# Hybrid attention layer: the adaLN gate row formed in the last stage instead of the third dilated stage

## The chip, the cores and the metric

One core of a Trainium2 chip runs the whole kernel. The metric is the device time of one execution in microseconds, the median of several; lower is better. Engines are TensorE (PE, with its weight loads PEld), VectorE (DVE), ScalarE (ACT), GpSimd (POOL) and SyncE (SP), which issues the transfers.

## The reference

One layer of a bidirectional encoder, batch 1, sequence 512, width 1024, all in float32:

```
mod = silu(c) @ w_ada + b_ada                 # c: (1, 1024), w_ada: (1024, 3072)
shift, scale, gate = split(mod, 3)
h = rms_norm(x, norm_pre) * (1 + scale) + shift
qa, ka, va, za, qd, kd, vd, zd, gm = split(h @ w_in)
ya = merge of 3 dilated window attentions (dilation 1, 4, 16), * silu(za)
yd = differential attention, rms_norm'd,                       * silu(zd)
ga, gb = split(sigmoid(gm), 2)
y = (ga * (ya @ w_proj_a) + gb * (yd @ w_proj_b)) @ w_out
out = x + gate[:, None] * rms_norm(y, norm_post)
```

The change concerns `gate`, a row of 1024 numbers that only the last line uses.

## The kernel before

Every float32 product is made of three faster passes over a high and a low part of each operand (`_hi`, `_lo`): hi x hi, hi x lo, lo x hi. ACT rounds an operand to its high part, DVE or POOL subtract to get the low part.

**Ticks.** `plan()` writes the order out by hand in 200 ticks. A tile of the projection `h @ w_in` (128 output channels by 512 positions) is 24 matmuls of 512 columns over two ticks, in one of four banks of `proj`; `v`, `a` tiles take one tick. Each engine's program is a loop over the ticks, and an engine waits at semaphores in that order; nothing overtakes on an engine's own queue. Stages 0 to 5 are the window attentions (12 ticks each: 0, 12, 24, 36, 48, 60; the attention steps of a stage run one stage after its projection), stages 6 to 9 the differential heads (from tick 72), and from tick 144 the last stage makes the gates and output projections: ga0, gb0, ga1, gb1 (tiles 84 to 91, ticks 144 to 159), a0, a1 (160 to 163), b0, b1 (tiles 96 to 99, ticks 164 to 171), ga2, gb2, ga3, gb3 (tiles 100 to 107, ticks 172 to 187), a2, a3, b2, b3 (188 to 199). Then come the products with `w_out`. The "third dilated stage" of the title is ticks 36 to 47: attention steps of stage 2 beside the projection tiles of stage 3. Ticks 48 to 59 and 60 to 71 have the same tiles and as many steps.

**Weights.** SP loads weights by halves of 512 KB into three raw buffers, three halves ahead of their cut; it waits for the cut that frees a buffer (L621). ACT makes w_hi (L907), POOL w_lo in four slices (L787), one block of weights ahead of its use; TensorE waits for each slice (L1731's products).

**Attention step.** Scores (TensorE), maxima and for diff heads a join (DVE), exponentials (ACT), transposes into the one bank `turned` (L1622), at_hi (ACT, L1049), at_lo (DVE, L1369), then the products with v into `sums` (L1654, L1656), which wait for at_lo. Before that bank is filled again, `turn_bank` makes TensorE wait for its reader.

**Last stage.** A tile's bank is left by ACT's tanh for ga/gb (L1023), after which DVE halves (L1323). For a and b DVE multiplies bank by gate (L1328), and for b adds both branches (L1332); ACT rounds that to g_hi (L1122), POOL makes g_lo (L866). TensorE's next use of a bank waits for the tanh, or the multiplication, of the tile four before.

**Gate row.** Only partition-wise work forms it. w_ada's last third is eight pieces of 128 x 1024; DVE adds them, each scaled by its silu(c) column, into `gate_row` (L1485 first, then L1488), so that a partition holds a part of the sum over c. TensorE multiplies by a matrix of ones (`gate_sum`, L1684), which adds over the partitions and gives every partition the whole row, in two halves of 512, in the bank `turned`. DVE adds b_ada (L1516) and multiplies by norm_post (L1520), both broadcast by SP into `za`. The pieces lie in `zd`, which is free until the first zd tile. The final part uses gate_row in L1543.

Of the kernel before, what the change touches and what calls it, by code (L numbers as in the profile page):

```python
# [28 lines left out]
D = 1024  # L29
S = 512  # L30
KT = D // P
NT = S // P
# [116 lines left out]
def build(nc, x, c, positions, w_ada, b_ada, norm_pre, w_in, lambda_q1, lambda_k1, lambda_q2,  # L149
# [5 lines left out]
    def by_tick(items, at):  # L155
        found = {}
        for i in items:
            found.setdefault(at(i), []).append(i)
        return lambda t: found.get(t, [])
# [17 lines left out]
    mix_at = by_tick(range(NT), lambda tt: mix_tick[tt])  # L177
    mix_turn_at = by_tick(range(NT), lambda tt: free_turn(mix_tick[tt] + 4))
    vt_at = by_tick([t for t in tiles if t.kind == "vt"], lambda t: free_turn(t.last + (1 if t.j else 2)))
    G_TICK = 36  # L180
    N_CH = 4
    gate_row_at = by_tick(range(2), lambda i: G_TICK + KT + 1 + i)
    ya_split_tick = T0[10] + 4
    LAST_TICK = max(END, max(s.pv for s in steps) + 5)


# [28 lines left out]
    turned_no = {}  # L215
# [67 lines left out]
    with ExitStack() as ctx:  # L283
# [3 lines left out]
        def sem(name):  # L287
            return ctx.enter_context(nc.semaphore(name))
# [111 lines left out]
        ada_loaded = [[sem(f"ada_loaded{ch}_{i}") for i in range(KT)] for ch in range(N_CH)]  # L400
        raw_loaded = [sem(f"raw_loaded{i}") for i in range(RAW)]
        first_loaded = [sem(f"first_loaded{i}") for i in range(RAW)]
        piece_loaded = [sem(f"piece_loaded{i}") for i in range(4)]
        gate_rows_loaded = sem("gate_rows_loaded")
        first_swapped = [sem(f"first_swapped{i}") for i in range(2)]
        trig_stored = sem("trig_stored")
# [133 lines left out]
        pos, angle, turns, complement = [merged[:, i * P:(i + 1) * P] for i in range(4)]  # L540
        trig = mstat[:].rearrange("p a b -> p (a b)").rearrange("p (a n) -> p a n", a=3)
        lam_in = rows_in[:, 4, 0:4 * HD].rearrange("p (i e) -> p i e", i=4)

        def turn_place(k):

# [63 lines left out]
        def _(sp):  # L609
# [79 lines left out]
            for t in range(8, LAST_TICK + 1):  # L689
                for half in prep_at(t):  # L690
                    if next_half < len(halves):
                        load_half(next_half)
                        next_half += 1
                for tile in tiles_done(t):
                    if tile.kind in "qk":
                        swap_heads(tile)
                for s in pv_at(t):
                    if s.last and s.head == 3:
                        store_rows(s.stage)

                if t == G_TICK - 1:
                    sp.wait_ge(rope_done, 4)
                    for kk in range(4):
                        sp.dma_start(zd[:, 2 * kk:2 * kk + 2, :].rearrange("p a s -> p (a s)"),
                                     w_ada_rows[:, kk, 2 * D:3 * D]).then_inc(piece_loaded[kk], 16)
                    za_rows = za[:].rearrange("p (r a) s -> p r (a s)", r=2)
                    sp.dma_start(za_rows[:, 0, :], b_ada[0, 2 * D:3 * D].partition_broadcast(P)).then_inc(gate_rows_loaded, 16)
                    sp.dma_start(za_rows[:, 1, :], norm_post[0].partition_broadcast(P)).then_inc(gate_rows_loaded, 16)
                if G_TICK <= t < G_TICK + 4:
                    kk = t - G_TICK  # L710
                    sp.wait_ge(piece_added, kk + 1)
                    sp.dma_start(zd[:, 2 * kk:2 * kk + 2, :].rearrange("p a s -> p (a s)"),
                                 w_ada_rows[:, kk + 4, 2 * D:3 * D]).then_inc(piece_loaded[kk], 16)
                for tt in mix_at(t + 2):
                    sp.wait_ge(rows_stored, ROWS_STORED)
                    if tt:
                        sp.wait_ge(merged_done, tt)
                    else:
                        for i in range(NT):
                            sp.dma_start(mix_in[:, i, :, :], scratch[:, i * P:(i + 1) * P, 4 * HD:OW].rearrange("n p f -> p n f")).then_inc(mix_in_loaded, 16)  # L720
                    sp.dma_start(rows_in[:], scratch[:, tt * P:(tt + 1) * P, :].rearrange("n p f -> p n f")).then_inc(rows_in_loaded, 16)
# [159 lines left out]
        def _(act):  # L881
# [101 lines left out]
            def leave_bank(tile):  # L983

                bank = proj[:, tile.u % 4, :]
                if tile.kind in "qk":
                    rope_copy(tile)
                    return
                if tile.kind in "ab":
                    return  # L990
                act.wait_ge(proj_done, tile.u + 1)
                if tile.kind == "vt":
                    n = vt_no[tile.u]
                    if n >= 2:
                        act.wait_ge(t_filled, turned_no["vt", vt_tiles[n - 2].u] + 1)
                    nc.scalar.activation(head_sums[:, tile.j, :].rearrange("p (c i) -> p c i", c=4),
                                         bank.rearrange("p (i c) -> p c i", c=4), ACT.Copy).then_inc(vt_copied, 1)
                elif tile.kind == "v":
                    if tile.which >= 2:
                        act.wait_ge(pv_done, last_step[tile.which - 2] + 1)  # L1000
                    dst = stage_mem(tile.which)["v"]
                    if tile.which == 0:
                        if tile.j % 2:
                            nc.scalar.activation(dst[:, tile.j - 1:tile.j + 1, 0, :], first_v(tile.j // 2), ACT.Copy).then_inc(v_hi_done, 2)
                    else:
                        nc.scalar.activation(dst[:, tile.j, 0, :], bank[:, 0:BW], ACT.Copy).then_inc(v_hi_done, 1)
                elif tile.kind == "zd":
                    if tile.u == min(t.u for t in tiles if t.kind == "zd"):
                        act.wait_ge(piece_added, KT)
                    nc.scalar.activation(zd[:, 2 * tile.which + tile.j, :], bank, ACT.Tanh, scale=0.5).then_inc(tanh_done, 1)  # L1010
                elif tile.kind == "za":
                    if tile.which == 0 and tile.j == 0:
                        act.wait_ge(gate_row_done, 1)
                    nc.scalar.activation(za[:, 2 * tile.which + tile.j, :], bank, ACT.Tanh, scale=0.5).then_inc(tanh_done, 1)
                else:
                    slot = gates[:, tile.which % 2, 2 * (tile.kind == "gb") + tile.j, :]
                    if tile.which < 2:
                        act.wait_ge(pv_done, last_step[STAGES - 2] + 1)
                        act.wait_ge(rope_lo_done, mults_of[STAGES - 1] + 1)
                        act.wait_ge(t_read, turned_no["ya", NT - 1] + 1)  # L1020
                    else:
                        act.wait_ge(g_lo_done, 2 * (tile.which - 2) + 2)
                    nc.scalar.activation(slot, bank, ACT.Tanh, scale=0.5).then_inc(tanh_done, 1)  # L1023
# [55 lines left out]
            for t in range(8, LAST_TICK + 1):  # L1079
# [35 lines left out]
                for tile in tiles_done(t):  # L1115
                    if tile.kind == "b":
                        n = 2 * tile.which + tile.j
                        act.wait_ge(ab_mixed, B_MIXED[n])
                        if n == 0:
                            act.wait_ge(pv_done, len(steps))  # L1120
                            act.wait_ge(t_read, len(turned_no))
                        nc.scalar.activation(g_hi[:, n, :], gates[:, tile.which % 2, tile.j, :], ACT.Copy).then_inc(g_hi_done, 1)  # L1122
            for tt in range(NT):
                for n_h, i in enumerate((1, 0)):
                    act.wait_ge(y_done, 2 * tt + n_h + 1)
                    if tt or n_h:
                        act.wait_ge(out_squares, 2 * tt + n_h)
                    nc.scalar.activation(za[:, i, :], proj[:, 2 * (tt % 2) + i, :], ACT.Square,
                                         accum_out=st[:, 24 + 2 * tt + i:25 + 2 * tt + i]).then_inc(out_squares, 1)
# [3 lines left out]
        def _(dve):  # L1133
# [320 lines left out]
            for t in range(8, LAST_TICK + 1):  # L1454
# [22 lines left out]
                        rope_add(tile)  # L1477
                for s in scale_at(t):
                    scale_head(s)
                if G_TICK <= t < G_TICK + KT:  # L1480
                    kk = t - G_TICK
                    dve.wait_ge(piece_loaded[kk % 4], 16 * (kk // 4 + 1))
                    piece = zd[:, 2 * (kk % 4):2 * (kk % 4) + 2, :].rearrange("p a s -> p (a s)")
                    if kk == 0:
                        ts_(gate_row[:], piece, silu_c[:, 1, 0:1], None, ALU.mult).then_inc(piece_added, 1)  # L1485
                    else:
                        dve.wait_ge(piece_added, kk)
                        stt(out=gate_row[:], in0=piece, scalar=silu_c[:, 1, kk:kk + 1], in1=gate_row[:],  # L1488
                            op0=ALU.mult, op1=ALU.add).then_inc(piece_added, 1)
# [406 lines left out]
```

## Time and profile before

| | |
|---|---|
| time of three runs | 837.82, 837.94, 839.5 us; median 837.94 |
| span of the profiled execution | 835.3 us, first to last instruction (its own full time is not listed; 2.6 us less than the median) |
| TensorE busy | 791.2 us, 95% |
| VectorE, ScalarE, GpSimd busy | 462.2, 360.6, 464.1 us |
| mean granted TensorE clock | 0.979 of full |
| moved by DMA | 95.39 MB, 114 GB/s mean |

Busy time counts overlapping matmuls once. The chain of work that ended last is mostly TensorE's (67% of the span), the largest line in it being the projection's L1731 (48%).

### The profile page before, as it was taken

How to read it: one execution, taken by the hardware profiler on the slowest of the kernel's cores; microseconds unless marked ns; L12 is line 12 of the kernel's file. 1: busy time of each engine (PE TensorE's matmuls, PEld its weight loads, DVE VectorE, ACT ScalarE, POOL GpSimd, SP SyncE). 2: the span in 40 equal slices, each digit the busy share in tenths (PEclk: the TensorE clock that was granted, in tenths of full speed). 3: DMA queues.
4: the chain of work that ended last, by engine and by line, in shares of the span. 5: the costliest groups of instructions: out<-in, count | busy, mean ns of one | idle time of the engine just before them, and what ended most of it. 6: DMA issues, size and time to landing. Idle time of an engine off the chain costs nothing.

```text
span 835.3 us, 12656 instructions
## 1 busy us (share of the span) xinstructions
PE 791.2 (95%) x4590; PEld 663.8 (79%) x4590; DVE 462.2 (55%) x715; ACT 360.6 (43%) x777; POOL 464.1 (56%) x616
## 2 busy tenths in 40 slices
PE   3989899998899999999979998998999999999997
PEld 2867798887688888888768787777887778888897
DVE  5855653647646363334686597678666653113632
ACT  6455445533354544434434545455466442323310
POOL 4742545546566573458485586779266276637200
PEclk9889999998999999999989999999999999999999
DMA  9943323385233333243522332243112123324431
GB/s 320 338 141 110 109 73 95 96 284 158 92 97 93 120 101 102 85 143 102 145 75 77 99 92 90 77 123 95 51 63 70 46 75 102 102 76 144 159 102 51
DMA packets 87076, 95.39 MB, mean 114 GB/s; under 512 B 9405, under 2 KB 78310, under 8 KB 87014
## 3 DMA queue, kind: packets, MB, share of 16 engines
q1 hardware_dynamic: 86944, 94.56, 36.6%
q8 instruction: 37, 0.61, 0.3%
q14 instruction: 25, 0.20, 0.1%
q10 hardware_dynamic: 70, 0.02, 0.0%
HBM read 78.53 MB, written 5.54 MB: 101 GB/s over the span
## 4 chain that ended last, share of the span: by engine, by line
PE 67%; DVE 14%; issue 7%; ACT 4%; POOL 3%; DMA 3%; SPq 2%; DVEq 0%; POOLq 0%; ACTq 0%
PE proj L1731 48%; PE proj L1850 4%; PE sums L1654 3%; PE turned L1622 2%; DVE dstat L1346 2%; POOL w_lo L787 2%; PE score L1604 2%; PE score L1570 2%; PE proj L1780 2%; PE sums L1656 2%; ACT probs L1031 2%; DMA rope_s<-rope_x 1%; DVE dstat L1362 1%; DVE at_lo L1369 1%; ACT junk L1063 1%
## 5 line engine op out<-in xcount | busy, mean ns | idle before, releaser
L787 POOL TENSOR_TENSOR w_lo<-raw,w_hi 128x256 fp32r<-128x256 f32 x376 | 299.7, 829 | 209.3 <-ACT w_hi L907 209.3
L1731 PE MATMUL proj<-h_hi,w_hi 128*128 128x512 f32 x560 | 231.5, 413 | 0.0
L1731 PE MATMUL proj<-h_hi,w_lo 128*128 128x512 f32 x560 | 221.6, 396 | 0.0
L1731 PE MATMUL proj<-h_lo,w_hi 128*128 128x512 f32 x560 | 220.1, 393 | 0.0
L1731 PEld LDWEIGHTS proj<-h_hi,w_hi 128*128 128x128 f32 x560 | 106.6, 190 | 30.3 <-issue 8.9
L1731 PEld LDWEIGHTS proj<-h_hi,w_lo 128*128 128x128 f32 x560 | 106.2, 190 | 24.0
L1731 PEld LDWEIGHTS proj<-h_lo,w_hi 128*128 128x128 f32 x560 | 106.9, 191 | 19.9 <-issue 0.5
L907 ACT ACTIVATE w_hi<-raw 128x1024 fp32r<-128x1024 f32 x96 | 100.3, 1054 | 10.4 <-PE proj L1731 7.7
L815 POOL TENSOR_TENSOR rope_x<-rope_x,cos_t 128x512 f32<-128x512 f32 x36 | 56.8, 1579 | 74.0 <-DMA rope_s<-rope_x 73.9
L1369 DVE TENSOR_TENSOR at_lo<-turned,at_hi 128x512 fp32r<-128x512 f32 x64 | 44.0, 688 | 59.7 <-ACT at_hi L1049 59.1
L1031 ACT ACTIVATE probs<-score,dstat 128x512 f32<-128x512 f32 x64 | 43.5, 685 | 59.5 <-DVE dstat L1346 59.5
L1654 PE MATMUL sums<-v,at_hi 128*128 128x128 f32 (+1 forms) x256 | 61.8, 311 | 7.1 <-DVE at_lo L1369 7.1
L1656 PE MATMUL sums<-v,at_lo 128*128 128x64 f32 (+1 forms) x256 | 58.0, 235 | 0.0
L1654 PEld LDWEIGHTS sums<-v,at_hi 128*128 128x128 f32 x256 | 49.0, 192 | 10.4 <-DVE at_lo L1369 8.8
L1039 ACT ACTIVATE probs<-score,rows_out 128x128 f32<-128x128 f32 (+1 forms) x96 | 37.3, 409 | 42.9 <-DVE rows_out L1353 36.0
L1282 DVE TENSOR_TENSOR rope_s<-rope_s,sin_t 128x512 f32<-128x512 f32 x36 | 37.1, 1032 | 29.1 <-DMA rope_s<-rope_x 29.1
L1656 PEld LDWEIGHTS sums<-v,at_lo 128*128 128x128 f32 x256 | 49.5, 193 | 1.9
L1049 ACT ACTIVATE at_hi<-turned 128x512 fp32r<-128x512 f32 x64 | 38.1, 596 | 26.3 <-PE turned L1622 25.9
L1622 PE MATMUL turned<-ident,probs 128*128 128x128 f32 x256 | 38.8, 274 | 10.4 <-DVE za L1448 6.5
L1731 PE MATMUL proj<-w_hi,h_hi 128*128 128x256 f32 x160 | 47.3, 295 | 0.0
L1622 PEld LDWEIGHTS turned<-ident,probs 128*128 128x128 f32 x256 | 30.5, 139 | 20.2 <-DVE za L1448 7.6
L1731 PE MATMUL proj<-w_hi,h_lo 128*128 128x256 f32 x160 | 46.0, 287 | 0.0
(284 smaller groups left out, 1517.0 us busy)
## 6 DMA issues: line engine op xcount, KB each, us to landing
raw<-in_w_in SPq DMA_DIRECT2D x85, 512.0 KB, 3.6
rope_s<-rope_x SPq DMA_DIRECT2D x144, 64.0 KB, 2.1
ada<-in_w_ada SPq DMA_DIRECT2D x24, 256.0 KB, 7.1
zd<-in_w_ada SPq DMA_DIRECT2D x8, 512.0 KB, 6.1
raw<-in_w_proj_b SPq DMA_DIRECT2D x8, 512.0 KB, 3.4
raw<-in_w_out SPq DMA_DIRECT2D x8, 512.0 KB, 3.5
rows_in<-window_rows SPq DMA_DIRECT2D x4, 792.0 KB, 5.0
window_rows<-rows_out SPq DMA_DIRECT2D x4, 528.0 KB, 3.7
```

Source lines behind the costliest of these rows:

```text
L787: nc.gpsimd.tensor_tensor(lo[:, k, :], raw_place(n)[:, k, :], hi.bitcast(F32)[:, k, :], ALU.subtract).then_inc(w_lo_done, 1)
L815: nc.gpsimd.tensor_tensor(at, at, cos_t[:], ALU.mult).then_inc(rope_cos_done, 1)
L907: nc.scalar.activation(w_place(half)[0], raw_place(n), ACT.Copy).then_inc(w_hi_done, 1)
L1031: ins = nc.scalar.activation(probs[:, s.s % 2, i, :], score[:, i, :], ACT.Exp, bias=dstat[:, s.s % 2, i:i + 1], accum_out=den0(s) if i == ...
L1039: ins = nc.scalar.activation(probs[:, s.s % 2, 0, i * w:(i + 1) * w], score[:, s.s % 2, i * w:(i + 1) * w], ACT.Exp, bias=rows_out[:, qt, ...
L1049: nc.scalar.activation(at_hi[:, s.s % 2, :], turned[:], ACT.Copy).then_inc(t_hi_done, 1)
L1282: tt_(other, other, sin_t[:], ALU.mult).then_inc(rope_sin_done, 1)
L1369: tt_(at_lo[:, s.s % 2, :], turned[:], at_hi[:, s.s % 2, :].bitcast(F32), ALU.subtract).then_inc(t_read, 1)
L1622: ins = nc.tensor.transpose(turned[:, m * P:(m + 1) * P], probs[:, s.s % 2, 0, m * P:(m + 1) * P], ident[:])
L1654: mm(both, hi[:, col:col + P], v[:, kt, :, col0:col0 + width], start=first, stop=False, skip_group_check=True)
L1656: ins = mm(sums[:, to:to + width], lo[:, col:col + P], v[:, kt, 0, col0:col0 + width], start=False, stop=last, skip_group_check=True)
L1731: ins = mm(dst, left, right, start=k == 0 and n == 0, stop=k == nk - 1 and n == 2, skip_group_check=tile.b == 2)
```

## The change

The gate row's work is moved from ticks 36 to 46 to ticks 165 to 184. A piece is added every second tick (166, 168, ... 180) instead of every tick (36 to 43), the two products with ones stand at ticks 182 and 184 instead of 45 and 46. The pieces pass through two places, the upper half of `zd`, instead of four: SP loads two at tick 165, once all eight heads' low parts are cut from `zd` (yd_lo_done), and the others as each piece is added. b_ada and norm_post go into `za` after its low parts are cut (ya_lo_done). ACT no longer waits at the first zd and za tile, but waits for the finished row ahead of the last part, where it writes into `za`.

```diff
-    G_TICK = 36
     N_CH = 4
-    gate_row_at = by_tick(range(2), lambda i: G_TICK + KT + 1 + i)
     ya_split_tick = T0[10] + 4
+    G_TICK = T0[10] + 22
+    piece_at = by_tick(range(KT), lambda kk: G_TICK + 2 * kk)
+    gate_row_at = by_tick(range(2), lambda i: G_TICK + 2 * KT + 2 * i)
...
+        def piece_place(kk):
+
+            at = 4 + 2 * (kk % 2)
+            return zd[:, at:at + 2, :].rearrange("p a s -> p (a s)")
...
                 if t == G_TICK - 1:
-                    sp.wait_ge(rope_done, 4)
-                    for kk in range(4):
-                        sp.dma_start(zd[:, 2 * kk:2 * kk + 2, :].rearrange("p a s -> p (a s)"),
-                                     w_ada_rows[:, kk, 2 * D:3 * D]).then_inc(piece_loaded[kk], 16)
+                    sp.wait_ge(yd_lo_done, KT)
+                    for kk in range(2):
+                        sp.dma_start(piece_place(kk), w_ada_rows[:, kk, 2 * D:3 * D]).then_inc(piece_loaded[kk], 16)
+                    sp.wait_ge(ya_lo_done, NT)
                     za_rows = za[:].rearrange("p (r a) s -> p r (a s)", r=2)
                     sp.dma_start(za_rows[:, 0, :], b_ada[0, 2 * D:3 * D].partition_broadcast(P)).then_inc(gate_rows_loaded, 16)
                     sp.dma_start(za_rows[:, 1, :], norm_post[0].partition_broadcast(P)).then_inc(gate_rows_loaded, 16)
-                if G_TICK <= t < G_TICK + 4:
-                    kk = t - G_TICK
-                    sp.wait_ge(piece_added, kk + 1)
-                    sp.dma_start(zd[:, 2 * kk:2 * kk + 2, :].rearrange("p a s -> p (a s)"),
-                                 w_ada_rows[:, kk + 4, 2 * D:3 * D]).then_inc(piece_loaded[kk], 16)
+                for kk in piece_at(t):
+                    if kk + 2 < KT:
+                        sp.wait_ge(piece_added, kk + 1)
+                        sp.dma_start(piece_place(kk), w_ada_rows[:, kk + 2, 2 * D:3 * D]).then_inc(piece_loaded[kk % 2], 16)
...
                 elif tile.kind == "zd":
-                    if tile.u == min(t.u for t in tiles if t.kind == "zd"):
-                        act.wait_ge(piece_added, KT)
...
                 elif tile.kind == "za":
-                    if tile.which == 0 and tile.j == 0:
-                        act.wait_ge(gate_row_done, 1)
...
+            act.wait_ge(gate_row_done, 1)
             for tt in range(NT):
...
-                if G_TICK <= t < G_TICK + KT:
-                    kk = t - G_TICK
-                    dve.wait_ge(piece_loaded[kk % 4], 16 * (kk // 4 + 1))
-                    piece = zd[:, 2 * (kk % 4):2 * (kk % 4) + 2, :].rearrange("p a s -> p (a s)")
+                for kk in piece_at(t):
+                    dve.wait_ge(piece_loaded[kk % 2], 16 * (kk // 2 + 1))
+                    piece = piece_place(kk)
```

Besides, `piece_loaded` has two semaphores instead of four, and ACT's wait before the first g_hi asks for the reads of the turned bank up to the first gate sum only.

## Rows read from the trace of the kernel before

**Rows 1.** the page: busy time by engine, TensorE's granted clock in 40 slices
```profile
PE 791.2 (95%) x4590; PEld 663.8 (79%) x4590; DVE 462.2 (55%) x715; ACT 360.6 (43%) x777; POOL 464.1 (56%) x616
...
PEclk9889999998999999999989999999999999999999
```

**Rows 2.** largest wait of TensorE, whole span, then in 187.99:228.20: total us, times, longest
```profile
PE sums L1654 <- DVE at_lo L1369: 7.1, 3, 3.2
...
PE sums L1654 <- DVE at_lo L1369: 4.1, 2, 3.2
```

**Rows 3.** timeline of ACT: last of seven bank readings that TensorE released
```profile
315.45 0.60 ACT L996 ACTIVATE head_sums<-proj 128x512 f32<-128x512 f32 x1 [3.13 <-PE proj L1731]
```

**Rows 4.** stretches: length, busy PE, PEld, DVE, ACT, POOL (instructions), clock, DMA share, GB/s
```profile
173.57:187.99 14.42, 14.42 (x95) 12.17 (x93) 6.77 (x8) 7.59 (x23) 6.91 (x8) 1.00 0.99 356
187.99:228.20 40.21, 34.59 (x176) 27.46 (x174) 26.93 (x28) 12.97 (x32) 25.16 (x20) 0.92 0.40 117
228.20:243.07 14.87, 14.69 (x95) 12.44 (x95) 5.47 (x9) 7.68 (x24) 6.46 (x9) 1.00 0.38 125
243.07:272.05 28.98, 28.98 (x174) 24.60 (x173) 17.89 (x20) 12.97 (x32) 20.05 (x20) 1.00 0.33 94
272.05:286.47 14.42, 14.42 (x95) 12.17 (x93) 4.05 (x6) 7.58 (x24) 6.39 (x9) 1.00 0.44 144
```

**Rows 5.** timeline of the third dilated stage, then L1488's durations (ns min/median/max)
```profile
193.13 6.00 POOL L787 TENSOR_TENSOR w_lo<-raw,w_hi 128x256 fp32r<-128x256 f32 x4
...
195.65 1.70 DVE L1488 SCALAR_TENSOR_TENSOR gate_row<-zd,silu_c,gate_row 128x1024 f32<-128x1024 f32 x1
...
197.27 0.68 DVE L1369 TENSOR_TENSOR at_lo<-turned,at_hi 128x512 fp32r<-128x512 f32 x1
...
198.01 0.33 PE L1654 MATMUL sums<-v,at_hi 128*128 128x128 f32 x1 [3.21 <-DVE at_lo L1369]
...
219.76 1.13 PE L1684 MATMUL turned<-gate_row,ones 128*128 128x512 f32 x2 [1.46 <-DVE at_lo L1369]
...
220.96 0.39 PE L1731 MATMUL proj<-h_lo,w_hi 128*128 128x512 f32 x1
...
L1488 DVE SCALAR_TENSOR_TENSOR gate_row<-zd,silu_c,gate_row x7: 1359/1719/2321, 181.0 to 211.0; 128x1024 f32<-128x1024 f32 x7
```

**Rows 6.** a finer stretch of the same stage
```profile
198.00:206.00 8.00, 7.99 (x48) 6.96 (x49) 7.92 (x8) 2.69 (x16) 7.32 (x6) 0.57 0.21 66
```

**Rows 7.** one stretch of the last stage
```profile
700.71:749.86 49.15, 49.15 (x217) 40.55 (x216) 9.47 (x11) 12.09 (x16) 27.17 (x36) 1.00 0.31 97
```

**Rows 8.** timelines of SP, DVE, ACT, POOL, TensorE around ticks 165 to 172
```profile
692.68 0.37 SPq L621 DMA_DIRECT2D raw<-in_w_in  x1
...
695.09 0.69 DVE L1328 TENSOR_TENSOR gates<-proj,gates 128x512 f32<-128x512 f32 x1 [3.73 <-PE proj L1731]
...
696.54 0.63 ACT L1122 ACTIVATE g_hi<-gates 128x512 fp32r<-128x512 f32 x1 [4.51 <-DVE gates L1332]
697.08 2.00 ACT L907 ACTIVATE w_hi<-raw 128x1024 fp32r<-128x1024 f32 x2
...
698.20 2.83 POOL L787 TENSOR_TENSOR w_lo<-raw,w_hi 128x256 fp32r<-128x256 f32 x4 [4.29 <-ACT w_hi L907]
700.99 1.29 POOL L866 TENSOR_TENSOR g_lo<-gates,g_hi 128x512 fp32r<-128x512 f32 x1
...
706.13 0.39 PE L1731 MATMUL proj<-h_hi,w_hi 128*128 128x512 f32 x1
```

**Rows 9.** first piece: SP and DVE timelines, then the page's issues and stretch's landings
```profile
173.04 2.69 SPq L704 DMA_DIRECT2D zd<-in_w_ada  x4
...
178.57 0.75 DVE L1485 TENSOR_SCALAR gate_row<-zd,silu_c 128x1024 f32<-128x1024 f32 x1 [3.17 <-DMA zd<-in_w_ada]
...
za<-in_norm_post SPq DMA_DIRECT2D x1, 512.0 KB, 8.7
...
raw<-in_w_in SPq DMA_DIRECT2D x85, 512.0 KB, 3.6
```

More of the change, by code:

```diff
@@ L402, in build @@
         first_loaded = [sem(f"first_loaded{i}") for i in range(RAW)]
-        piece_loaded = [sem(f"piece_loaded{i}") for i in range(4)]
+        piece_loaded = [sem(f"piece_loaded{i}") for i in range(2)]
         gate_rows_loaded = sem("gate_rows_loaded")
@@ L1120, in _ @@
                             act.wait_ge(pv_done, len(steps))
-                            act.wait_ge(t_read, len(turned_no))
+                            act.wait_ge(t_read, turned_no["gate", 0])
                         nc.scalar.activation(g_hi[:, n, :], gates[:, tile.which % 2, tile.j, :], ACT.Copy).then_inc(g_hi_done, 1)
+            act.wait_ge(gate_row_done, 1)
             for tt in range(NT):
```

## The prediction

> **What bounds the kernel now.** I read the page first: busy times by engine and the clock line [rows 1]. TensorE is busy 791.2 us, 95% of the span, and no other engine above 56%, so only what delays or lengthens TensorE's stream counts. Away from the start the clock line has two slices below 9, and the tenth (188 to 209 us) lies inside the stage that holds the gate row. Next the waits of TensorE alone [rows 2]: the largest sum is 7.1 us, of the sums' products (L1654) for DVE's at_lo (L1369), and 4.1 of it, with the longest wait, 3.2, falls inside that stage.
>
> Then I compared stages. The stages at ticks 36, 48 and 60 issue the same work per tick: four attention steps beside two q, two k and two transposed v tiles. ACT's reading of a bank, where TensorE released it, marks the same point in each; the last of seven such times is in [rows 3]. They cut the stretch in six, of which [rows 4] shows five. The first parts (4 ticks) last 14.42, 14.87 and 14.42 us. The rest (8 ticks) last 40.21 and 28.98, and the third stage's, 286.47 to 315.45, again 28.98. So the stage with the gate row is 11.23 us over its peers, and the next one is 0.45 us over at its start, where the last DVE passes of the gate row fall. Sum: **11.68 us** that this kernel spends because the gate row is there. I take the difference as the main term, since it holds effects of every kind.
>
> What it is made of [rows 5]: DVE's 128x1024 additions (L1488) take 1.36 to 2.32 us each. At 195.65 one starts, and at_lo, queued behind it on DVE, runs only at 197.27; TensorE's products wait for it 3.21 us, until 198.01. From 198 to 206 the granted clock is 0.57 on the mean [rows 6], a mixture of 1.2 and 2.4 GHz: 8 x 2 x 0.43 = 6.9 us at the lower level, 3.4 us lost. Waits are 4.1 in two ahead of L1654 [rows 2] and 1.46 ahead of the ones products, 5.6 in all, as 40.21 - 34.59 busy says too [rows 4]. The ones products themselves: from 219.76 to the second projection matmul behind them, 220.96, is 1.20 us. A projection matmul's spacing is 49.15 / 217 = 0.23 [rows 7], so 0.97 for one of the two sums, 1.9 for both. 5.6 + 3.4 + 1.9 = 10.9 of 11.23; the last 0.3 I can't place.
>
> The Trainium skill, "TensorE: Matmul & The Clock Gate", under "What's actually happening", says that the array's clock gate throttles after low activity and that sustained activity lifts it. The trace agrees: the lower level follows the 3.21 us wait.
>
> **The change part by part.** Removed from ticks 35 to 46: the L1485 pass (0.75 us [rows 9]), seven L1488 passes and four short passes (L1516, L1520) on DVE; the two ones products on TensorE; ten transfers of 512 KB on SP's queue, whose burst put the first part at a DMA share of 0.99 [rows 4]; and SP's waits for piece_added, behind which the rope swaps stood in its order. The stage should then run as its peers, 28.98 instead of 40.21, and the next one's start 14.42 instead of 14.87. Bounds: not less than the items found, 10.9. Not more than 11.7: the first part can't shrink, for a peer without the burst needs the same 14.42. **-11.7** (-10.9 to -11.7).
>
> Removed waits on ACT, before the first zd and za tile: by the order of ticks (46 against 73 and later) they were satisfied when reached. The semaphores fewer, the other count at the first g_hi (all earlier reads of that bank are over by then) and the new wait for gate_row_done (tick 184 against the end of tick 199): 0 each. If the last cover were gone, ACT's first squares would wait as long as the row is late.
>
> Added on TensorE: the two ones products at ticks 182 and 184. There the stream has no gap, 49.15 busy of 49.15 us, at clock 1.00 [rows 7], so they are paid in full: **+1.9** (up to 2.3, twice the busy time of 1.13 in [rows 5]). Their own waits: piece 7 is added at tick 180, two ticks (5.4 us) ahead, and the bank is free.
>
> Added on DVE: a pass every second tick, that is every 24 x 0.2265 = 5.4 us, where DVE is busy 9.47 of 49.15 us [rows 7]. 0.75 + 7 x 1.36 to 2.32 = 10 to 17 us fit into the 40 idle. At tick 182 DVE reads the first sum and then, by the program, waits for the second: some 5 us, behind which one gate's halving (L1323) stands. Who waits for that is the mixing of an `a` tile, after tick 188; the bank itself is given back by ACT's tanh. 0.
>
> Added on SP: at tick 165, behind its raw load of 692.68 [rows 8], two pieces and two broadcasts, 2 MB. Its wait for yd_lo is over, since tile 96, which uses all of yd_lo, ends before the mixing of tile 97 at 695.09. The next raw load waits for a POOL cut until 698.20 + 2.83 = 701.03 anyway, and the loads run three halves ahead: 0. Each later piece is 512 KB in 5.4 us, where the DMA share is 0.31 [rows 7].
>
> The tight place is the first piece [rows 8]. DVE waits for it at tick 166. Behind it on DVE is the mixing of tile 97 (695.09 before); behind that, on ACT, its g_hi (696.54) and then the w_hi cut of ga2 (697.08); behind that POOL's w_lo slices, g_lo, and the next half's slices. TensorE wants the first slice at 706.13 and the second half's first at 706.13 + 12 x 0.2265 = 708.85. Landing: a raw load alone takes 3.6 us, and the first piece of the old burst, issued at 173.04, kept DVE until 178.57, 5.5 us [rows 9]. So 693.1 + 3.6 to 5.5 = 696.7 to 698.6. Add 0.75 (the pass), 1.45 (695.09 to 696.54), 0.54 (to 697.08) and 1.12 (to 698.20): POOL starts at 700.6 to 702.5. Then 2.83 for four slices, 1.29 for g_lo and 0.71 for the next slice: 705.4 to 707.3 if DVE leaves POOL alone. Beside the L1488 passes four slices took 6.00 us instead of 2.83 [rows 5]; that is 3.2 more at most, 708.6 to 710.5. Against 708.85 this is a wait of 0 to 1.7 us; I take 0, being nearer to half of the surcharge than to all of it, and allow **0 to +1.7**. A wait of that size left the clock alone in the old stage: the 0.08 missing in 40.21 us [rows 4] is already 6.4 us at the lower level, all in [rows 6]. If the cover were gone, it costs one for one.
>
> The Trainium skill speaks against the change at this place: "GPSIMD Engine Reference", "Key points", says that GpSimd shares its SBUF interfaces with VectorE and contends with DVE instructions that have two SBUF inputs, as L1488 has. The trace agrees (6.00 against 2.83 for four slices). By the rule the sum would be the one with the wait, by the rows' milder end the one without; both are in the range.
>
> Sum on the execution's own span: -11.7 + 1.9 = -9.8. The span is 835.3 us, the median of the runs 837.94, 2.6 above; the page gives no time outside the span and the change touches none. So 825.5 for the span and **828.2 us** for the median.
>
> **The rivals.**
> A, a short stall in the last stage: the wait at ga2 comes out at 1 to 1.7 us, or its double with a second one at gb2. For: a margin near zero. Against: it takes the late landing and the full surcharge together. 829.2 to 831.5.
> B, part of the old stage's wait stays, since at_lo was late by the DMA burst's effect on the rope swaps and not by the additions, or since this stage follows another kind of stage. The 3.21 and its 3.4 of clock stay: 828.2 + 6.6 = 834.8. Against: the peers have the same swaps and lose nothing, and the first part equals its peer even under the burst.
> C, no gain: the last stage pays all 11.23 instead of 1.9, 837.5. Against: DVE is under 20% busy there [rows 7] and no attention step hangs on it.
> D, slower: the w_lo chain of ga2 is so late that TensorE waits 3.2 us at tile 100 and then loses 3.4 by the clock, and the same at gb2: 2 x 6.6 = 13.2, so 828.2 + 13.2 = 841.4. It decides from a POOL start over 9 us late, that is from a first piece landing after 704, 11 us after issue. For: one broadcast of the old burst took 8.7 us to land [rows 9]. Against: it was the last of six, here the pieces are first.
>
> **How the numbers follow.** Forecast 0.66, with 827.2 to 829.1 as its own range (the bounds of the two main terms and 0.1% of spread), A 0.18, B 0.07, C 0.05, D 0.04. The range of 8 in 10 takes in A: 827.0 to 831.5. A measurement of this kernel tells about 0.2% (1.7 us) from no change, so faster is below 836.3: forecast, A, B and a little of C, 0.92. Same is most of C, 0.05, and slower 0.03.
>
> **What would show it.** Right: no TensorE wait between 188 and 220 us and clock 1.00 there; 28.98 us for the old stage's second part and 14.42 for the next one's first; L1684 near tick 182 with some 1.2 us to the second projection matmul; an L1488 pass about every 5.4 us in the last stage. Wrong: a TensorE wait or a lower clock near the first ga2 tile, or a remainder over 28.98 in the old stage.

## The result, and the profile after

The changed kernel takes 826.16 us (median of 4 runs, 821.98 to 828.88) against 838.72 (4 runs, 837.82 to 844.86), a ratio of 0.9856 with an interval of 0.982 to 0.9893. The kernel is faster, as forecast, and the forecast's own ratio, 828.2 / 837.94 = 0.9884, lies inside the interval, but the median lies 0.84 us below the range of 827.0 to 831.5. Measured again (after_again, below) the ratio was 0.9891, 0.9866 to 0.9915, with a median of 828.53.

The profiled execution of the changed kernel is the slowest of the four: 828.88 us, 827.0 of them its span (the time between its first and last instruction). The page, as in [rows 1]:

```profile
span 827.0 us, 12655 instructions
...
PE 790.5 (96%) x4590; PEld 663.9 (80%) x4590; DVE 456.8 (55%) x715; ACT 360.1 (44%) x777; POOL 465.8 (56%) x616
...
PEclk9989999999999999999999999999999999999999
```

The stretches between the same seven bank readings as in [rows 4], for the old stage and the one behind it:

```profile
174.79:189.21 14.42, 14.42 (x95) 12.17 (x93) 4.06 (x6) 7.57 (x23) 6.35 (x9) 1.00 0.39 116
189.21:218.19 28.98, 28.98 (x174) 24.60 (x173) 16.61 (x20) 12.95 (x31) 20.16 (x20) 1.00 0.33 96
218.19:232.61 14.42, 14.42 (x95) 12.17 (x93) 4.06 (x6) 7.57 (x23) 6.37 (x9) 1.00 0.41 138
232.61:261.59 28.98, 28.98 (x174) 24.60 (x173) 16.82 (x20) 12.96 (x31) 20.18 (x20) 1.00 0.33 92
```

The stage that held the gate row now takes 28.98 us instead of 40.21 for its eight ticks, and the next one's start 14.42 instead of 14.87. That is the 11.68 us of the prediction to the hundredth. TensorE is busy without a gap in all of them, at clock 1.00. The burst is gone from the first part (DMA share 0.39, 0.99 before), which is no shorter for it.

In the last stage the ones products stand at ticks 182 and 184. TensorE's timeline of the first of them (the second, at 732.28, looks the same), and about the stretch of [rows 7], whose ends are not the same events, so that its length can't be compared:

```profile
725.93 1.02 PE L1685 MATMUL turned<-gate_row,ones 128*128 128x512 f32 x2
...
727.03 0.40 PE L1732 MATMUL proj<-h_lo,w_hi 128*128 128x512 f32 x1
```

```profile
690.25:741.30 51.05, 51.05 (x222) 41.37 (x221) 20.65 (x22) 14.08 (x18) 37.02 (x39) 1.00 0.46 157
```

TensorE is busy all the time at clock 1.00, with DVE busy 20.65 us there instead of 9.47. From 725.93 to 727.03 are 1.10 us, of them 0.23 the projection's own spacing. Between the bank readings ahead of and behind both products this execution falls back by 1.8 us against the one before (ACT's tanh of tile 103 is 10.13 us earlier than before, that of tile 106 8.32), 0.9 for each product. So the last stage pays 1.8. The two main terms thus hold: -11.7 + 1.8 = -9.9.

The span is 8.3 us shorter, not 9.9. Of these 1.6 us, 1.2 are there before either stage begins (the first bank reading is at 174.79, 173.57 before), and the kernel before, profiled again without any change, has it at 174.69.

The tight place of [rows 8], where the first piece delays the weights of the first ga2 tile, by the timelines of SP, DVE, ACT, POOL and TensorE:

```profile
682.94 0.98 SPq L710 DMA_DIRECT2D zd<-in_w_ada  x2
...
687.48 0.75 DVE L1486 TENSOR_SCALAR gate_row<-zd,silu_c 128x1024 f32<-128x1024 f32 x1 [6.28 <-DMA zd<-in_w_ada]
...
690.13 1.99 ACT L912 ACTIVATE w_hi<-raw 128x1024 fp32r<-128x1024 f32 x2
...
691.25 4.27 POOL L792 TENSOR_TENSOR w_lo<-raw,w_hi 128x256 fp32r<-128x256 f32 x4 [7.50 <-ACT w_hi L912]
...
696.73 3.28 POOL L792 TENSOR_TENSOR w_lo<-raw,w_hi 128x256 fp32r<-128x256 f32 x4
...
695.99 0.39 PE L1732 MATMUL proj<-h_hi,w_hi 128*128 128x512 f32 x1
...
698.73 0.39 PE L1732 MATMUL proj<-h_hi,w_hi 128*128 128x512 f32 x1
```

DVE waited 6.28 us for piece 0, until 4.54 us after its issue. The w_hi cut of ga2 begins at 690.13; counted from TensorE's first matmul of tile 100 (695.99, before 706.13), it comes 3.2 us later than before. POOL's first four slices take 4.27 us beside DVE's passes (2.83 before). The second half's slices start at 696.73 and take 0.8 us on the mean (3.28 for four), and TensorE wants the first at 698.73: about 1 us to spare, and no wait.

### The profile page after: what moved, and what is told of

Read it like the earlier page. It is cut to its first block, busy times and chain, and to the rows that moved or that the text cites. A ratio compares the mean times of both kernels' runs of the same rounds, so it can differ in the third digit from the quotient of the medians.

```text
span 827.0 us, 12655 instructions
## 1 busy us (share of the span) xinstructions
PE 790.5 (96%) x4590; PEld 663.9 (80%) x4590; DVE 456.8 (55%) x715; ACT 360.1 (44%) x777; POOL 465.8 (56%) x616
## 4 chain that ended last, share of the span: by engine, by line
PE 72%; DVE 13%; issue 7%; ACT 4%; POOL 1%; DMA 1%; SPq 1%; DVEq 0%; POOLq 0%; ACTq 0%
PE proj L1732 52%; PE proj L1851 4%; PE sums L1655 3%; PE turned L1623 3%; PE score L1605 2%; DVE dstat L1348 2%; PE score L1571 2%; PE proj L1781 2%; ACT probs L1032 2%; PE sums L1657 2%; DVE dstat L1364 1%; DVE q_lo L1304 1%; ACT junk L1064 1%; DVE turned L1177 1%; DVE at_lo L1371 1%
## 5 line engine op out<-in xcount | busy, mean ns | idle before, releaser
L1732 PE MATMUL proj<-w_lo,h_hi 128*128 128x256 f32 x160 | 46.4, 290 | 0.0
```

The costliest lines, as they stand in the source:

```text
L1732: ins = mm(dst, left, right, start=k == 0 and n == 0, stop=k == nk - 1 and n == 2, skip_group_check=tile.b == 2)
```

## The experiments

**after_again.** The changed kernel, unaltered.

> The changed kernel once more, unaltered, to measure the size again. The profile of the change shows -11.7 us in the dilated stages, +1.9 for the ones products in the last stage, and +1.2 (opening) and +0.3 elsewhere that I take for differences between executions. Theory 1, the sum is right and the first four runs happened to be short: the median is 9 to 11 us under the kernel before (ratio 0.987 to 0.989), and the new profile has other differences in the opening and the differential stages, of either sign, with the same -11.7 and +1.9. Theory 2, there is a further steady gain that the first profile missed: again 12 us or more (ratio 0.986 or less), and the same place gains in both profiles.

Median 828.53 us of 6 runs (825.57 to 831.01), 9.3 below the kernel before (837.84 of 17 runs, 834.04 to 842.37), ratio 0.9891 (0.9866 to 0.9915). Its profile has the same -11.68 in the dilated stages and +1.8 in the last one. Outside them it differs from the kernel before otherwise than the first profile did: 0.4 us later by the end of the opening, and 2.1 us gained between the dilated and the last stage. That fits theory 1, that the first four runs happened to be short; the two intervals overlap, so the medians alone don't decide it.

**no_row.** The kernel before, with the pieces' transfers, the additions, the ones products, both broadcasts and the last passes left out.

```diff
-    gate_row_at = by_tick(range(2), lambda i: G_TICK + KT + 1 + i)
+    gate_row_at = by_tick([], lambda i: i)
...
-                if t == G_TICK - 1:
-                if G_TICK <= t < G_TICK + 4:
-                if G_TICK <= t < G_TICK + KT:
...
+            link(nc.vector.memset(gate_row[:], 1.0))
```

> The kernel before without the gate row: no piece loaded, no addition, no ones product; the row is filled with ones at the end. Theory 1: the third dilated stage becomes like its peers (28.98 us for its last eight ticks, 14.42 for the next four), 11.7 us under the kernel before, and 1.9 us under the changed kernel. If the last stage of the changed kernel pays more than the ones products (the additions, the pieces' transfers), the distance to the changed kernel is over 3 us.

```profile
189.70:218.68 28.98, 28.98 (x174) 24.59 (x173) 16.64 (x20) 12.97 (x31) 20.19 (x20) 1.00 0.33 96
218.68:233.10 14.42, 14.42 (x95) 12.17 (x93) 4.06 (x6) 7.58 (x23) 6.40 (x9) 1.00 0.43 138
```

28.98 and 14.42: the changed kernel's old stage takes exactly what a stage without a gate row takes. The last stage has no added time. Ratio 0.9853 (0.9832 to 0.9874), median 825.96: 2.6 us under after_again, for which the profile's places give 1.8. The additions cost TensorE nothing in the last stage that a profile shows; the 0.8 left over is within the spread of the runs.

**narrow_adds and narrow_loads.** The kernel before, with the additions or the transfers made narrow.

```diff
 narrow_adds
-                        stt(out=gate_row[:], in0=piece, scalar=silu_c[:, 1, kk:kk + 1], in1=gate_row[:],
+                        stt(out=gate_row[:, 0:8], in0=piece[:, 0:8], scalar=silu_c[:, 1, kk:kk + 1], in1=gate_row[:, 0:8],
...
 narrow_loads
...
-                                     w_ada_rows[:, kk, 2 * D:3 * D]).then_inc(piece_loaded[kk], 16)
+                                     w_ada_rows[:, kk, 2 * D:2 * D + 128]).then_inc(piece_loaded[kk], 16)
...
```

> The kernel before with the transfers of all eight pieces as they were, but the seven L1488 additions over 8 of the 1024 columns. It leaves out most of the sum. Theory 1 (at_lo was late because additions stood before it on DVE's queue): the 3.21 us wait and the stretch at half clock are gone; what stays is the two ones products, 1.9 us, and perhaps some wait of SP's queue: 31 to 32.5 us for the eight ticks, 8 to 10 us under the kernel before. Rival B (the transfers' burst made at_lo late): the wait stays, 38 to 40 us, and the total is within 3 us of the kernel before.

> The kernel before with all additions in full, but each piece's transfer only 128 of the 1024 columns. It leaves out most of w_ada's last third. Theory 1: the additions still hold DVE, the wait for at_lo stays over 2 us and the clock still falls, 37 to 41 us for the eight ticks, at most 3 us under the kernel before. Rival B: the wait goes with the burst, 31 to 33 us for the eight ticks, 7 to 10 us under.

The eight ticks in each, narrow_adds first, with DVE's timeline of narrow_adds with the durations of L1488 (ns, min/median/max):

```profile
188.06:223.14 35.08, 31.40 (x176) 24.91 (x174) 21.86 (x28) 12.97 (x31) 21.06 (x20) 1.00 0.44 135
...
206.43 0.69 DVE L1282 TENSOR_TENSOR rope_s<-rope_s,sin_t 128x512 f32<-128x512 f32 x1 [2.90 <-DMA rope_s<-rope_x]
207.04 1.22 DVE L1488 SCALAR_TENSOR_TENSOR gate_row<-zd,silu_c,gate_row 128x8 f32<-128x8 f32 x1
208.19 0.68 DVE L1369 TENSOR_TENSOR at_lo<-turned,at_hi 128x512 fp32r<-128x512 f32 x1
...
L1488 DVE SCALAR_TENSOR_TENSOR gate_row<-zd,silu_c,gate_row x7: 294/649/1257, 180.8 to 207.0; 128x8 f32<-128x8 f32 x7
```

```profile
191.70:231.17 39.47, 34.34 (x176) 27.50 (x174) 26.86 (x28) 12.97 (x31) 24.41 (x20) 0.91 0.25 76
```

narrow_adds: 35.08 us, clock 1.00; ratio 0.9928 (0.9904 to 0.9951). The long wait and the half clock are gone, so additions of full length are needed for them. But 6.1 us over the peers stay, where I expected 2 to 3.5: the two ones products and the 1.46 us wait ahead of them, and two waits of TensorE for at_lo, 0.43 and 1.75 us. At the second, at_lo (208.19) stands behind a rope pass (L1282) that waited 2.90 us for its swap and behind a small addition of 1.22.

narrow_loads: 39.47 us, clock 0.91; ratio 0.9993 (0.9967 to 1.002). That is 0.7 us less than the kernel before, but the kernel before differs from itself by 0.9 there (before_again, below), so no cost of the transfers' bytes is shown. Rival B in its plain form, the burst of bytes, is out.

A part of it, swaps that come late, is in. DVE's rope passes near the two waits, in the kernel before and then in the changed kernel:

```profile
191.33 0.69 DVE L1282 TENSOR_TENSOR rope_s<-rope_s,sin_t 128x512 f32<-128x512 f32 x1 [4.77 <-DMA rope_s<-rope_x]
...
210.37 0.69 DVE L1282 TENSOR_TENSOR rope_s<-rope_s,sin_t 128x512 f32<-128x512 f32 x1 [2.91 <-DMA rope_s<-rope_x]
```

```profile
188.42 0.69 DVE L1284 TENSOR_TENSOR rope_s<-rope_s,sin_t 128x512 f32<-128x512 f32 x1 [0.64 <-DMA rope_s<-rope_x]
...
204.00 0.69 DVE L1284 TENSOR_TENSOR rope_s<-rope_s,sin_t 128x512 f32<-128x512 f32 x1 [0.31 <-DMA rope_s<-rope_x]
```

The same two waits are 4.03 and 2.90 us in narrow_adds, 0.94 and 2.98 in narrow_loads, 2.66 and 2.83 in sums_late, but 0.63 and 0.30 in no_row and 0.59 and 0.24 in sums_only. So every version that handles pieces in this stage has late swaps, the later of the two always, with full or narrow transfers and additions, and no version without pieces has. DVE works in the order of its queue: a late swap holds it back (206.43 above), and the addition behind the rope pass adds its length before at_lo's turn comes. Why the swaps are late, SP's waits for piece_added or its raw loads behind a slower POOL, no run tells apart.

**sums_late and sums_only.** The change cut in two. In sums_late, made from the changed kernel, only the products and what follows them are moved; in sums_only they stay, and no piece is loaded or added.

```diff
 sums_late, against the changed kernel
-    piece_at = by_tick(range(KT), lambda kk: G_TICK + 2 * kk)
+    P_TICK = 36
+    piece_at = by_tick(range(KT), lambda kk: P_TICK + kk)
...
 sums_only, against the kernel before
...
-                if G_TICK <= t < G_TICK + KT:
+                if t == G_TICK:
+                    nc.vector.memset(gate_row[:], 1.0).then_inc(piece_added, KT)
```

> The change cut in two: the pieces are loaded and added in ticks 35 to 43 as before, only the ones products, the two broadcasts and the four last DVE passes are moved to the last stage. Theory 1 as mended by narrow_adds (additions cost 5.1 of the 11.2 us, the rest is the ones products, the wait ahead of them and swaps that come late): the eight ticks take 34 to 37 us, the next four 14.42, the last stage pays 1.9 for the products, so 3 to 6 us under the kernel before. Rival: the additions are the whole cost beside the 1.9 (my prediction's reading): 38.3 us for the eight ticks and a total equal to before within 1 us.

> The other half alone: no piece is loaded or added (the row is filled with ones at tick 36 by one pass), the ones products, broadcasts and last DVE passes stay in the third dilated stage. It leaves out w_ada's last third. Mended theory 1: the ones products cost their 1.9 and the 1.46 us wait ahead of them, and the next stage its 0.45: 32.3 us for the eight ticks, 14.9 for the next four, 7 to 8.5 us under the kernel before. Rival: in narrow_adds the late swaps were what cost the remaining 6.1, by the burst and SP's waits: then this kernel is at 31 us or less, as nothing of them is left; if instead it is near 35, the sums alone make at_lo late.

The eight ticks and the four after them, sums_late first:

```profile
189.65:226.62 36.97, 32.07 (x174) 26.55 (x173) 26.28 (x26) 12.95 (x31) 25.16 (x20) 0.91 0.41 134
226.62:241.04 14.42, 14.42 (x95) 12.17 (x93) 4.06 (x6) 7.57 (x23) 6.39 (x9) 1.00 0.29 92
```

```profile
189.18:221.59 32.41, 30.91 (x176) 25.06 (x174) 17.44 (x22) 12.96 (x32) 19.35 (x20) 1.00 0.30 90
221.59:236.45 14.86, 14.67 (x95) 12.42 (x95) 5.48 (x9) 7.66 (x23) 6.44 (x9) 1.00 0.37 125
```

sums_late is 7.99 us over its peers' 28.98, and 0 in the next four ticks; ratio 0.9965 (0.9946 to 0.9984). sums_only is 3.43 over, plus 0.44 in the next four; ratio 0.9906 (0.9887 to 0.9925). Together 11.86, against 11.68 for both at once: they add up, within the 0.9 us by which this stage differs between two executions of the kernel before. The 3.43 is the 1.9 of the products and the 1.46 us wait ahead of them. The pieces cost 8.0: in sums_late TensorE waits 1.15 and 3.75 us for at_lo, and the rest is the lower clock. Additions of full length account for 5.1 of it (40.21 - 35.08). Some 2.2 stays with short additions, the size of narrow_adds' two waits for at_lo; how much of these is the late swap and how much the small additions is not told apart.

**piece_last.** The changed kernel, with piece 0 last in the burst.

```diff
-                    for kk in range(2):
-                        sp.dma_start(piece_place(kk), w_ada_rows[:, kk, 2 * D:3 * D]).then_inc(piece_loaded[kk], 16)
                     sp.wait_ge(ya_lo_done, NT)
...
+                    sp.wait_ge(yd_lo_done, KT)
+                    for kk in (1, 0):
+                        sp.dma_start(piece_place(kk), w_ada_rows[:, kk, 2 * D:3 * D]).then_inc(piece_loaded[kk], 16)
```

> The changed kernel, with the burst at tick 165 in the other order: the two broadcasts, piece 1, and piece 0 last. In the changed kernel piece 0 kept DVE 4.5 us after its issue and TensorE had about 1 us to spare at the second half of the first ga2 tile. Theory of the tight place: piece 0 is 2.5 to 4 us later, and TensorE waits 1.5 to 3 us for w_lo at tile 100, one for one beyond the margin, clock kept: total 1.5 to 3 us over the changed kernel. Rival (the cover is thicker, or DVE's order doesn't carry through): no wait, total equal.

DVE's pass over piece 0, and TensorE's waits from 680 to 720 us:

```profile
691.85 0.75 DVE L1486 TENSOR_SCALAR gate_row<-zd,silu_c 128x1024 f32<-128x1024 f32 x1 [10.91 <-DMA zd<-in_w_ada]
...
PE proj L1732 <- POOL w_lo L792: 2.7, 3, 1.4
```

The piece comes 4.4 us later by the span's time, 4.6 by the place in the stream, and TensorE waits for POOL's w_lo, three times, 2.7 us, at clock 1.00. Between the readings of tiles 91 and 100 it loses 4.0 us to the changed kernel, more than the 1.5 to 3 I expected: the matmuls' starts have four gaps there, 3.5 us together beyond their spacing, so a wait costs the stream more than the idle time that the profile counts. The median is 832.96, ratio 0.993 (0.9909 to 0.9951). The tight place is where the prediction put it.

**every_tick.** The changed kernel, a piece every tick.

```diff
-    piece_at = by_tick(range(KT), lambda kk: G_TICK + 2 * kk)
+    piece_at = by_tick(range(KT), lambda kk: G_TICK + kk)
```

> The changed kernel with a piece every tick (166 to 173) in the last stage, as the old stage had it, instead of every second tick. Theory of the tight place: DVE waits for pieces 1 and 2 before it mixes tiles 97 and 98, so g_hi, the w_hi cut of ga2 and its w_lo come 1.5 to 4 us later than in the changed kernel, whose margin is about 1 us: TensorE waits 1 to 4 us at tiles 100 and 101. Rival: the pace is of no matter, since DVE is mostly idle there: total equal to the changed kernel's within 1 us.

Timelines of SP, DVE, ACT and TensorE, and a stretch with its clock:

```profile
697.87 0.38 SPq L627 DMA_DIRECT2D raw<-in_w_in  x1
698.30 0.51 SPq L718 DMA_DIRECT2D zd<-in_w_ada  x1
...
702.82 1.36 DVE L1489 SCALAR_TENSOR_TENSOR gate_row<-zd,silu_c,gate_row 128x1024 f32<-128x1024 f32 x1 [5.57 <-DMA zd<-in_w_ada]
707.01 1.28 DVE L1489 SCALAR_TENSOR_TENSOR gate_row<-zd,silu_c,gate_row 128x1024 f32<-128x1024 f32 x1 [2.83 <-DMA zd<-in_w_ada]
...
709.65 0.63 ACT L1123 ACTIVATE g_hi<-gates 128x512 fp32r<-128x512 f32 x1 [11.74 <-DVE gates L1334]
710.19 1.99 ACT L912 ACTIVATE w_hi<-raw 128x1024 fp32r<-128x1024 f32 x2
...
712.18 0.77 PE L1732 MATMUL proj<-h_hi,w_hi 128*128 128x512 f32 x1 [3.84 <-POOL w_lo L792]
...
710.00:720.00 10.00, 7.82 (x23) 5.94 (x24) 4.42 (x4) 4.76 (x7) 8.69 (x10) 0.66 0.28 95
```

Median 837.06, ratio 0.9989 (0.997 to 1.0009): the whole gain is gone, far more than the 1 to 4 us that I expected. The waits are 5.0 us (0.18 + 0.96 at tile 100, 3.84 at gb2's first tile, where I expected none). The mean clock falls to 0.66 over ten microseconds, which is 6.8 at the lower level and 3.4 lost. Together these are 8.4 of the 8.8 us by which this execution falls behind the changed one. DVE is not the bottleneck; it waits 5.57 and 2.83 us for pieces. SP issued those only behind a raw load, which waits for POOL's cut, which waits for ACT's w_hi, which stands behind a g_hi that DVE has still to feed. Every link of this ring stands in the order of its queue, and at a piece per tick there is no slack left between two of them.

**sums_f32r and f32r_later.** The changed kernel with the row cut in two and the product in two fast passes, at ticks 182 and 184, then at 184 and 186.

```diff
...
-                mm(turned[:], ones[:], gate_row[:, i * S:(i + 1) * S], start=True, stop=True).then_inc(t_filled, 1)
...
+                for n in range(2):
+                    ins = mm(turned[:], g_hi[:, 6, 0:P], row_part(n)[:, i * S:(i + 1) * S], start=n == 0, stop=n == 1)
+                ins.then_inc(t_filled, 1)
 f32r_later
-    gate_row_at = by_tick(range(2), lambda i: G_TICK + 2 * KT + 2 * i)
+    gate_row_at = by_tick(range(2), lambda i: G_TICK + 2 * KT + 2 + 2 * i)
```

> The changed kernel, with the row cut into a high part (ACT) and a low part (DVE) at tick 181 and the ones product made of two of the faster passes instead of one float32 product. Theory: each product takes 0.45 to 0.5 us of TensorE's stream instead of 0.93, the row's cost in the last stage falls from 1.86 to 0.9 to 1.0 us, the two cuts are hidden: 0.9 us under the changed kernel, which only the profile's places can show. Rival: the two weight loads of ones cost more than they save, or ACT's and DVE's cuts delay a gate: no gain.

> As sums_f32r, with the two products at ticks 184 and 186 instead of 182 and 184. In sums_f32r TensorE waited 0.83 us for the low part ahead of the first product, and the products themselves took 0.5 us. Theory: with two ticks more the wait is gone and the row costs the last stage 0.9 to 1.0 us of TensorE's stream instead of 1.86, so the kernel is 0.9 us under the changed kernel; the median can't show it, the places in the profile can. Rival: DVE's pass for the low part or its later wait for the second product delays a gate that an a tile needs: a wait of TensorE after tick 188.

The first product of each, sums_f32r first:

```profile
723.05 0.47 PE L1700 MATMUL turned<-g_hi 128*128 128x512 f32 x1 [0.83 <-DVE g_lo L1507]
...
723.58 0.40 PE L1748 MATMUL proj<-h_hi,w_hi 128*128 128x512 f32 x1
```

```profile
727.45 0.39 PE L1700 MATMUL turned<-g_hi 128*128 128x512 f32 x1
727.68 0.39 PE L1700 MATMUL turned<-g_lo,g_hi 128*128 128x512 f32 x1
727.91 0.39 PE L1748 MATMUL proj<-h_hi,w_hi 128*128 128x512 f32 x1
```

In sums_f32r TensorE waited 0.83 us for the low part, and by the tanh times of tiles 104 to 106 the last stage falls back by 2.1 us, more than the changed kernel's 1.8; I had expected 0.9. In f32r_later the product takes 0.46 us, there is no wait for it, and the last stage falls back by 1.0 us instead of 1.8. Medians of 828.93 and 828.34, ratios 0.9885 (0.9859 to 0.9911) and 0.9893 (0.9865 to 0.992): not to be told from the changed kernel, as 0.8 us is a tenth of a per cent. By the profile's places f32r_later is the best of the versions that compute the row.

**before_again.** The kernel before, a second look.

> The kernel before once more, unaltered, for a second profile. If the differences outside the dilated stages and the last stage (opening, ticks with the merge) are between executions and not the change's, two profiles of the same kernel differ there by 1 to 3 us too, and agree within 0.1 us in the third dilated stage (40.2 us for the eight ticks). Rival: the kernel before repeats itself there, and the changed kernel's differences belong to the change.

837.49 us, span 835.7. The eight ticks:

```profile
189.11:228.41 39.30, 34.54 (x176) 27.48 (x174) 26.97 (x28) 12.96 (x31) 25.12 (x20) 0.91 0.40 120
```

39.30 us, not 40.21: there the kernel before differs from itself by 0.9 us (the longest wait for at_lo was 2.4 instead of 3.2), more than the 0.1 I expected. It is 1.1 us later at the end of the opening, gains 1.5 us in the merge's ticks (497 to 544 us), and has lost that again by 595. So such differences come without any change.

## Why the prediction was wrong

**The range.** The step that failed is in "How the numbers follow": the term for the spread of the runs, put at 0.1% (0.8 us), and with it a lower end of 827.0. Three runs within 1.7 us suggested that. The ten runs of the changed kernel in two sets reach over 9 us (821.98 to 831.01) with a standard deviation of 2.8, and 17 runs of the kernel before over 8 (834.04 to 842.37). Of all ways to choose four of those ten runs, 39% have a median below 827.0; so the miss is of the size of chance. The median of all ten is 827.6, and the forecast of 828.2 is 0.6 from it. The range had room above for stalls and none below for chance.

**The main term** (-11.7) held: 11.68 in both profiles of the changed kernel and in no_row. In before_again it is 10.8, so on another execution I'd have read 0.9 less; the agreement to the hundredth is luck. Its size came from comparing like stages, not from the cause.

**Its make-up** was right in size and half right in cause. I read 4.1 of waits for at_lo and 3.4 of clock, 7.5 together, where the pieces alone measure 8.0; and 1.9 of products with 1.46 of their wait, where the products alone measure 3.4 and 0.4 in the next stage. But I laid the waits for at_lo to the additions alone. Full-length additions account for 5.1 of the 8.0, and rope swaps come late wherever pieces are handled. My reason against rival B, that the peers have the same swaps and lose nothing, passed over this: the peers' swaps are not late (0.64 us of waiting against 4.77).

**The price in the last stage** (+1.9) held: 1.8 in both profiles. So did the zeros for ACT, for SP (TensorE has no wait in the last stage that it had not before) and for DVE's stop between the two sums (5.7 us, nobody waited).

**The tight place** held in its links: I had the piece's pass begin 3.6 to 5.5 us after issue (4.5 measured), a margin from +0.2 to -1.7 us with all of POOL's surcharge of 3.2 us and +3.4 to +1.5 with none (surcharge 1.4 and margin about +1 measured). piece_last and every_tick show that it is real, and rival A with it, only not at this pace.

**Rival C was argued away for a wrong reason.** "DVE is under 20% busy there" does not protect: in every_tick DVE was busy for a third of the time (23.5 of 70 us from 680 to 750), and the gain was lost all the same, by waits for transfers in a ring of queues. What protects the changed kernel is the second tick between pieces, the only thing that every_tick takes away.

The Trainium skill, "GPSIMD Engine Reference", "Key points", has contention of GpSimd with DVE instructions of two SBUF inputs; the trace agrees (4.27 us for four slices against 2.83), and it took part of the margin, not the gain.

Of the clock: it stayed at 1.00 through the 1.46 us wait of sums_only and the 1.75 us wait of narrow_adds, and it fell to 1.2 GHz (0.50) before the end of the 3.84 us wait of every_tick and about 1 us after the 3.21 us wait of the kernel before.

## What to carry to other kernels

Price a moved step by comparing its stage with a stage of the same work without it: here that gave 11.68 us, where adding up waits, clock and products gave 10.9 and missed the cost in the stage behind. Then leave parts out one at a time to learn the cause, since a wait is seen at the last link and not at the first. Where a step's load is issued from a queue that also serves others, the pace counts, not the engine's free time: follow the ring from the load's issue to the one who feeds that queue. And take the spread between runs from more than three of them before setting a range.

## What the runs showed that I had not expected

An addition of 8 columns (narrow_adds' L1488) took 0.29 to 1.26 us, median 0.65, in the place where one of 1024 columns took 1.36 to 2.32: cutting the width by a factor of 128 saved only about a microsecond a pass. And a float32 product of 128x512 with ones took 0.9 us of TensorE's stream (the tile's bank reading came 6.35 us after the last one instead of 5.44), where two fast passes over a high and a low part took 0.46 to 0.50 (5.94).
